# First two forget-gate units as plain float32 products, with a reordered start, in an eight-core streaming encoder step

## The diff under test

TensorE first runs 24 products of two constant tiles into a bank that is not read. Units 0 and 1 are multiplied as they arrive, as plain float32 with a float32 copy of the scaled activations (`hs`), into columns 0 to T0 of the four F banks; the second four norm products follow directly behind them, and units 2 and 3 then add to the same banks from halves, the first block of unit 2 as three separate matmuls (`first_halves`). ScalarE loads its Exp table at the start, makes `hs`, works out r ahead of the halves of units 4 to 7, and makes the high halves of units 0 and 1 (still needed by the prefix steps) last. VectorE makes low halves in the order 2, 3, 4, 6, and that of unit 0 after the last F bank; GpSimd makes that of unit 1 after the first prefix gain. The loads of units 8 to 11 are issued ahead of two constants (`reset`, `maskf`).

```diff
--- before.py
+++ after.py
@@ -67,6 +67,7 @@
 U_FO = (72, 186)
 U_V, U_U, U_C, NU = 94, 110, 126, 208
 RING0 = U_Q
+WARM = 24
 SPLIT = U_U
 XR0, XH0 = U_G, U_ABO
 
@@ -138,7 +139,9 @@
     return u % 2 == 1
 
 
-LOW_COUNT = [sum(on_pool(v) == on_pool(u) for v in range(u + 1)) for u in range(SPLIT)]
+SPLIT_ORDER = [*range(2, 8), 0, 1, *range(8, SPLIT)]
+HIGH_PLACE = {u: i + 1 for i, u in enumerate(SPLIT_ORDER)}
+LOW_PLACE = {u: sum(on_pool(v) == on_pool(u) for v in SPLIT_ORDER[:i + 1]) for i, u in enumerate(SPLIT_ORDER)}
 RAW, HIGH = ring(R, RX, XR0), ring(H, HX, XH0)
 
 
@@ -195,7 +198,7 @@
         stored = sem("stored")
 
         hi_done, lo_dve, lo_pool, unit_used = sem("hi_done"), sem("lo_dve"), sem("lo_pool"), sem("unit_used")
-        hf_ready = sem("hf_ready")
+        hf_ready, hs_ready = sem("hf_ready"), sem("hs_ready")
 
         grp_done, bank_free, half_sum = sem("grp_done"), sem("bank_free"), sem("half_sum")
         half_out, full_sum = sem("half_out"), sem("full_sum")
@@ -270,6 +273,7 @@
         trr = at("trr", [P, 2, P], F32R, con_at + 4 * C_TRI)
         vec = at("vec_s", [P, NVEC])
         rcol = at("rcol", [P, 4])
+        warm = at("warm", [P, 4])
         prc = at("prc", [P, 16])
         tmp_at = top[0]
         tmp = at("tmp", [P, 2, 2, XC])
@@ -336,6 +340,7 @@
         win_b = late("win_b", [P, HEADS, HCOL + XC])
         cinv = late("cinv_s", [P, HEADS, XC])
         assert o2 <= raw_at + 4 * 4096
+        hs = at("hs_f", [P, 4, T0], F32, wh_at + 3 * 4096)
         poolw = at("poolw_s", [P, HEADS, P], F32, wh_at + 3 * 4096)
         yab = at("yab", [P, KD, 2, T0], F32R, xt_at)
         assert xt_at + KD * 2 * T0 * 4 <= xt_at + 3 * 8192
@@ -400,7 +405,7 @@
 
         def lo_sem(u):
 
-            return (lo_pool if on_pool(u) else lo_dve), LOW_COUNT[u]
+            return (lo_pool if on_pool(u) else lo_dve), LOW_PLACE[u]
 
         def used(u):
 
@@ -470,10 +475,10 @@
                     unit(u)
                 sy.dma_start(con[:, 0:C_ONE], con_d[:, 0:C_ONE]).then_inc(con_loaded, 16)
                 prefix(0)
+                for u in range(8, 12):
+                    unit(u)
                 sy.dma_start(reset[:, :], reset_d).then_inc(tree_loaded, 16)
                 sy.dma_start(maskf[:, :, :], mask_d).then_inc(tree_loaded, 16)
-                for u in range(8, 12):
-                    unit(u)
                 prefix(1)
                 for u in range(12, 16):
                     unit(u)
@@ -544,10 +549,10 @@
                         pe.wait_ge(bank_free, g - 3)
                     return ps[g % 4]
 
-                def feature_block(bank, T, hi, lo, rhs, first, last):
-
-                    pe.matmul(bank[:, 0:2 * T], hi, rhs, start=first, stop=False)
-                    return pe.matmul(bank[:, 0:T], lo, rhs[:, 0, :], start=False, stop=last)
+                def feature_block(bank, T, hi, lo, rhs, first, last, skip=False):
+
+                    pe.matmul(bank[:, 0:2 * T], hi, rhs, start=first, stop=skip, skip_group_check=skip)
+                    return pe.matmul(bank[:, 0:T], lo, rhs[:, 0, :], start=False, stop=last or skip, skip_group_check=skip)
 
                 def column_unit(u, g, c0, T, n, ks=None):
 
@@ -648,23 +653,47 @@
                         mm = pe.matmul(norm_bank(n)[0:m, 2 * i:2 * i + 2], r[0:1, c:c + m], ones[0:1, 0:2], start=True, stop=True)
                     mm.then_inc(rcol_mm, 1)
 
+                def plain_quarter(u):
+
+                    pe.wait_ge(wfi_loaded[u], 16)
+                    for j in range(HEADS):
+                        for k in (2 * u, 2 * u + 1):
+                            if j == 0:
+                                pe.wait_ge(hs_ready, k + 1)
+                            pe.matmul(ps[j][:, 0:T0], wfr[:, 0, k, j * P:(j + 1) * P], hs[:, k, :], start=k == 0, stop=True,
+                                      skip_group_check=True)
+
+                def first_halves(k, j):
+
+                    w = slice(j * P, (j + 1) * P)
+                    for part, lhs in ((0, wfh), (1, wfh), (0, wfl)):
+                        c = T0 if part else 0
+                        pe.matmul(ps[j][:, c:c + T0], lhs[:, 0, k, w], h[:, k, part, S0:XC], start=False, stop=True,
+                                  skip_group_check=True)
+
                 pe.wait_ge(con_set, 4)
+                for _ in range(WARM):
+                    pe.matmul(ps[5][:, 0:P], mean_w, ones, start=True, stop=True)
                 for d in range(KD // 2):
                     norm_product(d)
-
-                for u in range(U_F, U_F + 4):
+                plain_quarter(0)
+                plain_quarter(1)
+                for d in range(KD // 2, KD):
+                    norm_product(d)
+
+                for u in range(U_F + 2, U_F + 4):
                     pe.wait_ge(*lo_sem(u))
                     for j in range(HEADS):
                         for k in (2 * u, 2 * u + 1):
                             if j == 0:
                                 pe.wait_ge(h_lo, k + 1)
+                            if k == KD // 2:
+                                first_halves(k, j)
+                                continue
                             mm = feature_block(ps[j], T0, wfh[:, 0, k, j * P:(j + 1) * P], wfl[:, 0, k, j * P:(j + 1) * P],
-                                               h[:, k, :, S0:XC], k == 0, k == KD - 1)
+                                               h[:, k, :, S0:XC], False, k == KD - 1, True)
                         if k == KD - 1:
                             mm.then_inc(grp_done, 1)
-                    if u == U_F + 2:
-                        for d in range(KD // 2, KD):
-                            norm_product(d)
                 rms_columns(0, ((S0, P), (S0 + P, T0 - P)))
 
                 for b, (c, m) in enumerate(((S0, P), (S0 + P, T0 - P))):
@@ -927,7 +956,7 @@
 
                     if u >= SPLIT or on_pool(u):
                         return
-                    dve.wait_ge(hi_done, u + 1)
+                    dve.wait_ge(hi_done, HIGH_PLACE[u])
                     if u < RING0:
                         t, k = divmod(u, 4)
                         hi, rw, lo = (w[:, t, 2 * k:2 * k + 2, :] for w in (wfh, wfr, wfl))
@@ -1013,32 +1042,30 @@
 
                     t, k = divmod(u, 4)
                     hi, rw, lo = (w[:, t, 2 * k:2 * k + 2, :] for w in (wfh, wfr, wfl))
-                    dve.wait_ge(hi_done, u + 1)
+                    dve.wait_ge(hi_done, HIGH_PLACE[u])
                     dve.tensor_tensor(lo, rw, hi.bitcast(F32), ALU.subtract).then_inc(lo_pool, 1)
 
                 dve.wait_ge(vec_loaded, 16)
                 for half in range(2):
                     dve.wait_ge(x_loaded[half], 16)
-                    h_low(0, 4 * half)
-                    h_low(0, 4 * half + 1)
-                    low(2 * half)
-                    h_low(0, 4 * half + 2)
-                    h_low(0, 4 * half + 3)
-                    first_odd(2 * half + 1)
+                    for d in range(4 * half, 4 * half + 4):
+                        h_low(0, d)
+                low(2)
+                first_odd(3)
                 low(4)
+                low(6)
                 dve.wait_ge(r_ready, 1)
 
                 for j in range(HEADS):
                     take_halves(G_F + j, S0, T0)
                     summed(kt[:, j, 0:T0], G_F + j, 0, T0).then_inc(z_own, 1)
-                    if j == 1:
-                        low(6)
                 dve.wait_ge(rcol_mm, 1)
                 dve.tensor_copy(rcol[:, 0:1], ps[7][:, 0:1]).then_inc(rcol_ready, 1)
                 dve.tensor_copy(rcol[0:T0 - P, 1:2], ps[7][0:T0 - P, 2:3]).then_inc(rcol_ready, 1)
                 zo, lo = kt[:, :, 0:T0], bt[:, :, 0:T0]
                 dve.wait_ge(z_own, HEADS)
                 dve.scalar_tensor_tensor(lo, zo, -1.0, zo, ALU.mult, ALU.min).then_inc(a_own, 1)
+                low(0)
 
                 def prefix_low(n):
                     dve.wait_ge(xth_ready, n + 1)
@@ -1440,6 +1467,10 @@
                                     .then_inc(y_gain, 1)
                     rms(n)
 
+                def table(i, f):
+
+                    act.activation(warm[:, i:i + 1], con[:, C_EPS:C_EPS + 1], f)
+
                 def prefix_square(n):
                     act.wait_ge(xk_loaded, 16 * (n + 1))
                     act.activation(xk[:, :], xk[:, :], ACT.Square, scale=float(D) ** -0.5,
@@ -1451,17 +1482,22 @@
                         act.wait_ge(I_mm, n - 1)
                     act.activation(xth[:, n % 2], xt[:, n % 2], ACT.Copy).then_inc(xth_ready, 1)
 
+                act.wait_ge(con_set, 4)
+                table(0, ACT.Exp)
                 act.wait_ge(vec_loaded, 16)
-                for half in range(2):
-                    act.wait_ge(x_loaded[half], 16)
-                    for i in range(2):
-                        for d in range(2):
-                            h_high(0, 4 * half + 2 * i + d)
-                        high(2 * half + i)
```

(21 more changed lines are left out.)

## The computation

```python
def rms_norm(x, gain):
    xf = x.astype(jnp.float32)
    y = xf * lax.rsqrt(jnp.mean(xf * xf, axis=-1, keepdims=True) + EPS)
    return (y * gain.astype(jnp.float32)).astype(x.dtype)

def ab_mixer(h, s_hgrn, pool_hist, pos0, lb, w_in, out_gain, pool_w, pool_scale, w_out):
    proj = jnp.einsum('btd,de->bte', h, w_in)
    ...
    q, fz, i_in, g, p = proj[..., :o1], proj[..., o1:o2], proj[..., o2:o3], proj[..., o3:o4], proj[..., o4:]
    log_f = jnp.logaddexp(jnp.log(lb), jnp.log1p(-lb) + jax.nn.log_sigmoid(fz))
    k = (1.0 - lb) * jax.nn.sigmoid(-fz)
    ...
    yb, pool_new = multiscale_pool(p, pool_hist, pos0, pool_w, pool_scale)
    mix = jnp.einsum('bte,ed->btd', jnp.concatenate([o, yb], axis=-1), w_out)
    return mix, s_new, pool_new

# trunk: per layer rms_norm -> ab_mixer (layer 0) or chunk_mlp_mixer (layer 1) -> residual,
# then rms_norm -> conv_ffn -> residual; last a final rms_norm. D_MODEL = 1024, 8 k-blocks of 128.
```

## Where the time went without the edit

| | |
|---|---|
| time, median of 3 runs | 643.1 us (642.24 to 643.9) |
| profiled execution, its own time | 641.97 us |
| span of its slowest core | 640.4 us (cores 634.6 to 640.4) |
| granted TensorE clock, mean by core | 0.988 to 0.994 |
| TensorE busy | 613.1 us (96%) |
| VectorE / ScalarE / GpSimd busy | 361.6 / 292.8 / 177.7 us |
| chain that ended last | PE 73%, DVE 8%, issue 7%, DMA 6%, ACT 3% |

### One profiled run, no edit

One profiled execution on the slowest core, in us unless ns is written; L12 is line 12 of the kernel. 1 busy time (PEld: TensorE's weight loads), 2 busy tenths in 40 slices (PEclk: granted clock), 3 DMA queues, 4 the chain that ended last, 5 costly groups with the idle time before them and its releaser, 6 DMA issues.

```text
span 640.4 us, 12038 instructions; the slowest of 8 cores (634.6 to 640.4 us)
## 1 busy us (share of the span) xinstructions
PE 613.1 (96%) x3982; PEld 570.5 (89%) x3982; DVE 361.6 (56%) x643; ACT 292.8 (46%) x543; POOL 177.7 (28%) x113
## 2 busy tenths in 40 slices
PE   5999999999999899998999999999999999999995
PEld 4888778788989799998989997789999999999995
DVE  4688656664459799989998763327310133334001
ACT  5463556655577577757657665324111311111112
POOL 3454712310025633333645763303001000000000
PEclk9999999999998899999999999999999999999998
DMA  8952572210528477698656775668758687888811
GB/s 246 331 205 49 150 247 67 67 69 1 186 94 244 125 225 224 191 304 293 196 189 203 209 220 181 190 199 257 233 179 259 231 276 263 258 260 266 266 60 39
DMA packets 37551, 124.17 MB, mean 194 GB/s; under 512 B 7057, under 2 KB 7457, under 8 KB 37218
## 3 DMA queue, kind: packets, MB, share of 16 engines
q1 hardware_dynamic: 37490, 123.39, 61.4%
HBM read 121.96 MB, written 1.41 MB: 193 GB/s over the span
## 4 chain that ended last, share of the span: by engine, by line
PE 73%; DVE 8%; issue 7%; DMA 6%; ACT 3%; SPq 1%; DVEq 1%; ACTq 0%
PE banks L575 19%; PE banks L549 14%; PE banks L621 12%; PE banks L727 8%; PE banks L894 7%; PE banks L550 7%; DMA rawx<-w 2%; DMA wfr<-w 2%; DMA xk<-xpk 1%; PE banks L675 1%; PE banks L755 1%; DVE yy L1241 1%; PE banks L716 1%; DVE banks L969 1%; DVE wlx L936 1%
## 5 line engine op out<-in xcount | busy, mean ns | idle before, releaser
L549 PE MATMUL banks<-h,wh 128*128 128x420 f32 (+1 forms) x288 | 91.4, 378 | 5.4 <-DVE h L950 3.2
L550 PE MATMUL banks<-h,wl 128*128 128x210 f32 (+1 forms) x352 | 91.9, 261 | 0.0
L1690 POOL TENSOR_TENSOR wl<-raw,wh 128x1024 fp32r<-128x1024 f32 x21 | 54.1, 2580 | 93.3 <-ACT wh L1369 93.3
L575 PE MATMUL banks<-hf,raw 128*128 128x148 f32 x608 | 77.8, 289 | 0.0
L575 PEld LDWEIGHTS banks<-hf,raw 128*128 128x128 f32 x608 | 77.0, 190 | 0.0
L550 PEld LDWEIGHTS banks<-h,wl 128*128 128x128 f32 x352 | 68.0, 193 | 0.1
L549 PEld LDWEIGHTS banks<-h,wh 128*128 128x128 f32 x288 | 54.9, 191 | 9.0 <-issue 6.8
L1606 ACT ACTIVATE banks<-apad,vec_s 128x210 f32<-128x210 f32 (+1 forms) x44 | 22.0, 501 | 68.8 <-DVE apad L977 68.8
L1369 ACT ACTIVATE wh<-raw 128x1024 fp32r<-128x1024 f32 x44 | 45.7, 1053 | 11.8 <-PE banks L550 11.8
L549 PE MATMUL banks<-h,whx 128*128 128x420 f32 x160 | 49.4, 371 | 0.3 <-DVE gate L977 0.3
L575 PE MATMUL banks<-hf,rawx 128*128 128x148 f32 x352 | 45.7, 289 | 0.4 <-DVE gate L977 0.4
(11 more groups left out here) (251 smaller groups left out, 1396.2 us busy)
## 6 DMA issues: line engine op xcount, KB each, us to landing
raw<-w SPq DMA_DIRECT2D x136, 512.0 KB, 4.9
rawx<-w SPq DMA_DIRECT2D x64, 512.0 KB, 4.9
wfr<-w SPq DMA_DIRECT2D x8, 512.0 KB, 11.5
xt<-xpt SPq DMA_DIRECT2D x7, 512.0 KB, 7.8
xk<-xpk SPq DMA_DIRECT2D x7, 512.0 KB, 8.9
lng_s<-lng SPq DMA_DIRECT2D x1, 1024.0 KB
lnb_s<-lnb SPq DMA_DIRECT2D x1, 1024.0 KB
x<-xin SPq DMA_DIRECT2D x2, 452.0 KB, 6.8
```

Of the source, the lines that this page charges most:

```text
L549: pe.matmul(bank[:, 0:2 * T], hi, rhs, start=first, stop=False)
L550: return pe.matmul(bank[:, 0:T], lo, rhs[:, 0, :], start=False, stop=last)
L575: mm = pe.matmul(bank[:, 0:T1], raw_unit(u)[:, k * P:(k + 1) * P], src[:, k, :], start=k == 0, stop=k == KD - 1)
L1690: pool.tensor_tensor(lo, rw, hi.bitcast(F32), ALU.subtract).then_inc(lo_pool, 1)
```

## Measured

Slower: a run takes 0.51% more time than it did.

| | before | after |
|---|---|---|
| time, median | 643.36 us (5 runs, 642.24 to 643.99) | 646.87 us (5 runs, 645.34 to 647.38) |
| ratio after / before | | 1.0051, 95% interval 1.0035 to 1.0066 |
| profiled execution, its own time | 641.97 us | 647.38 us |
| span of its slowest core | 640.4 us | 645.9 us |
| TensorE busy | 613.1 us | 620.9 us |

The change makes the kernel about 3.5 us slower.

A forecast was written before the change was run, and what follows sets the result against it. The prediction took TensorE to bound the kernel but for two early waits, with VectorE setting the pace up to the pooling products. Only VectorE's own gain, taken as 0.8 us, was left, giving 642.3 us, range 640.2 to 644.2.

The forecast's parts named there:

- TensorE's own work: Start of TensorE: constant products end near 9 us, then norm 1.7, plain products 6.4, norm 1.7, halves 5; F ends near 24.
- The wait of 1.16 us in I: TensorE's wait in I for a low half: goes, as unit 6's low half now precedes VectorE's bank work; mostly not kept.
- Where the gain goes: At the pooling products: TensorE arriving 1 us earlier waits 1 us longer; only VectorE's own gain remains, 0 to 2 us.
- the end of VectorE's F chain: VectorE on the F banks: ends about where it did, near 32 us, because GpSimd's low halves now run beside it.
- the gain of 0 to 2 us: What VectorE itself gains, all that remains of the change: 0 to 2 us, taken as 0.8.
- The strongest way to slower: Constant products stay slow to 13 us, F ends near 28, kernel takes about 646 us; chance of slower 0.10.

## Review

### Why the prediction was wrong

The prediction was 642.3 us, no change, with VectorE's work as the limit; the kernel took 646.87 us, ratio 1.0051.

**The main cause.** The change makes the low half of weight unit 1 (the weights less their rounded high half) late and on GpSimd, where it runs beside VectorE's additions over the banks of F, the forget gate's products. VectorE's third addition then takes 1.83 us instead of 0.38, and the rest of VectorE's path to the pooling products follows later. With that one low half moved from GpSimd to VectorE, into a wait that VectorE has, and all else as after, the kernel took 1.0010 of the time of before (0.9993 to 1.0026). With the halves of units 0 and 1 made early again it took 1.0008 (0.9997 to 1.0020). In both, the pooling products start at 76.1 us; after the change they start at 77.6 us, and before it at 75.8 us (means of eight cores).

**TensorE's own work: right.** The prediction summed the new start of TensorE to an end of F near 24 us. It was 23.2 us, from 8.2 us of constant products, 1.7 of norm, 5.9 of plain products (6.4 forecast) and 1.7 of norm. The wait of 1.16 us in I went, as forecast. Without the constant products the ratio was still 1.0064 (1.0044 to 1.0083), so they cost nothing that shows.

**Where the gain goes: right as a mechanism.** The prediction said that a TensorE that arrives earlier only waits, and that what remains is what VectorE gains or loses. With the halves of units 0 and 1 early again TensorE starts Q, its products for the queries behind F and I, 0.9 to 1.1 us earlier than before (36.6 and 36.8 us against 37.7), the pooling products start at 75.9 and 76.1 us against 75.8, and the time is that of before.

**The failing step: the end of VectorE's F chain.** The chain is VectorE's scaling and adding of the four F banks, with one last instruction over the whole sum. The prediction put its end "about where it did, near 32 us", although it named the low halves by GpSimd that now run beside it. On the slowest core its last instruction started at 33.9 us and ended near 35.0; the mean start over the cores moved from 31.5 to 33.6 us. That term was taken as zero and is +2.1 us. It has two parts. VectorE came to its first F bank 0.7 us later (24.9 against 24.2 us), with a low half of 2.66 us just ahead of it, beside GpSimd; and the chain from there took 8.7 us instead of 7.3, although a low half of 1.21 us had been taken out of it. On this term rested the gain of 0 to 2 us, taken as 0.8, that the forecast left to VectorE; at the pooling products it was a loss of 1.8 us instead. The chain can be tested by itself: with 2.9 us of unused work added to it in the kernel before, the pooling products came 2.3 us later, and its one execution took 643.62 us against 640.89. In all kernels measured but one, the pooling products start 43.7 to 44.3 us behind the chain's last instruction (means of eight cores); the exception, 46.2 us, is the one that moved GpSimd's low half to where it slows VectorE behind F.

Why an addition suffers and a scaling doesn't can be read from the operands. The additions read two tiles in SBUF, the engines' working memory; the scaling of a bank reads PSUM, where TensorE leaves its sums, and one tile in SBUF, and stays at 0.36 us beside the same GpSimd instruction. The Trainium skill (SBUF — State Buffer, "Who interferes with whom") says that "A DVE instruction with two SBUF inputs contends with a GpSimd instruction that reads SBUF", through an interface that the two share, and that one with at most one SBUF input, outside the two-port modes, does not. The trace agrees: 1.83 against 0.38 us for the additions, 0.36 in either case for the scaling.

**Not forecast: TensorE's wait and the clock.** The late chain leaves TensorE idle for 3 us ahead of Q, and on four of eight cores the granted clock right behind it was 0.50, the lower of its levels, 1.2 of 2.4 GHz; in the kernel before no core fell between 30 and 130 us. The Trainium skill (TensorE: Matmul & The Clock Gate, "Part 1: The HAM clock gate") says that the clock is gated down after idleness; the trace agrees with it on those four cores, while the other four, which waited 2.9 to 3.5 us, kept the higher level. From the start of Q to the pooling products the four took 39.7 us and the others 39.3, so up to there the lower clock cost about 0.4 us on each. Filling that wait with constant products kept the clock up there and left a ratio of 1.0035 (1.0020 to 1.0049). So a part of the loss stays without it; how much of the rest is the wait's or the clock's is open, as that interval overlaps with that of the change (1.0035 to 1.0066), and as the mean core span stood 1.9 us above before with the wait filled and 4.7 us above it without.

**What stays open.** Of the 5.0 us between the mean spans of the two profiled executions (637.6 and 642.6 us), 1.8 us were there when the pooling products started and 4.0 us at 135 us; the rest came later. Four cores, only one of them among the four above, ran at the lower clock there, three near 88 us and one at 121 us, behind waits of about 1 to 1.6 us. Without the constant products no core fell there, and the ratio was 1.0064 all the same. That this part goes too when the GpSimd half is moved is measured (the ratios above); by which waits it arises was not isolated.

**The strongest way to slower, as told ahead,** was that the constant products would stay at the slow pace until 13 us. They ended at 9.95 us. So the kernel did become slower, by a path that the forecast had treated as even.

### What to carry to other kernels

When work moves to a later point, look at who runs beside it there: an instruction on GpSimd that nobody waits for cost about 1.45 us on VectorE's path, more than the wait of 1.16 us that the change removed on TensorE. Move such work into a wait of the engine that it would disturb. Moving it elsewhere on GpSimd can only move the collision: with it behind the low halves of units 9 and 11 (and VectorE's low half of unit 6 behind the first F bank) the F chain was nearly back where it had been, and the ratio was 1.0079 (1.0050 to 1.0109). And price VectorE's instructions by what GpSimd does at that moment, two-input additions in SBUF above all, not by their length when alone.

### What the runs showed of the hardware

- A VectorE subtraction of 128x1024 with both inputs in SBUF took 1.21 us alone and 2.3 to 3.4 us beside GpSimd; the 128x210 addition went from 0.38 to 1.83 us. I had expected such costs to even out.
- Plain float32 products of 210 columns took 0.18 us per matmul instruction (5.86 us for 32) at the full clock, on raw weights with no halves to be made first; the 16 products took 5.9 us, and 16 blocks of halves about 5.
- A wait of 3 us on TensorE was followed by the lower clock on four cores of eight with the same program, and not on the other four.
